# First gate and up pair of each feed-forward by plain products instead of the seven-product scheme

### Which function is being tuned?

```python
D_MODEL = 1024; D_FF = 2816; DEPTH = 2
def swiglu(x, wg, wu, wd):
    return (jax.nn.silu(x @ wg) * (x @ wu)) @ wd
def half_ffn_block(x, wg, wu, wd, g, b):
    return layer_norm(ALPHA * x + 0.5 * swiglu(x, wg, wu, wd), g, b)
def reference(...):
    for layer in range(DEPTH):
        xp = half_ffn_block(xp, *ffn1); xs = half_ffn_block(xs, *ffn1)
        # mixer A (layer 0) or B (layer 1), then a layer norm
        xp = half_ffn_block(xp, *ffn2); xs = half_ffn_block(xs, *ffn2)
```

### Which lines change?

The first pair of each feed-forward is computed by eight plain block products (`q` 0 to 7): gate first, both token halves at a time and both hidden columns, tile by tile (`gate_steps`), then up (`up_steps`). The seven-product scheme begins with the second pair, which now has the alternating order. Activation splits of the first four tiles are made for all 640 tokens; sums of the first pair's weights go away. Behind the norm ScalarE and VectorE run new sequences (`into_ffn`). The raw slots are free for the next loads when the plain weights are split. In the prologue the second half of the input is loaded ahead of the up weights, and the gate products of the first half stand between the input's transposes.

```diff
-    HEAD = 4 * RING
+    PLAIN = 2 * KH
+    HEAD = PLAIN + 2 * RING
+    PN = 2 * (DP - 1)
...
     def op_pair(kind, dp, j):
-        if dp == 0:
-            return 2 * FIRST.index(j) + kind
         if dp == 1:
-            return (2 + kind) * RING + j
+            return PLAIN + 2 * FIRST.index(j) + kind
...
         def x_block(x, k):
-            return x[:, 0, k, :] if k < KH else x[:, 1:3, k - KH, :]
+            return x[:, 0:7:6, k, :] if k < KH else x[:, 1:3, k - KH, :]
...
             for j in FIRST:
                 for kind in range(2):
-                    pair_step(kind, 0, j)
-            for kind in range(2):
-                for j in range(RING):
                     pair_step(kind, 1, j)
...
(ScalarE)
+            def plain_silu(f, col):
+                act.wait_ge(f_mm, OPS * f + 3 + col)
+                if f:
+                    act.wait_ge(h_done, h_no(f, 0))
+                nc.scalar.activation(sil[:, 2 * col:2 * col + 2, :], ps[:, 2 * col:2 * col + 2, 0:TH], ACT.Silu).then_inc(p_silu, 1)
+
+            def into_ffn(f):
+                high(f, 7)
+                high(f, 8)
+                plain_silu(f, 0)
+                plain_silu(f, 1)
+                high(f, 9)
+                high(f, 10)
+                high_diff(f, 0)
+                high(f, 11)
+                high_diff(f, 1)
+                high(f, 12)
+                high(f, 13)
+                high(f, 14)
...
(ScalarE, pair_step)
                     high(f, q + RING)
-                    if q in (0, 2, 4, 6):
-                        high_diff(f, q // 2)
+                    if q in (9, 11):
+                        high_diff(f, (q - 5) // 2)
+                    if q == 14:
+                        high_h(f, 0)
...
(VectorE, down: what came ahead of the norm)
-                sums(f, 0, 0)
                 def between():
-                    sums(f, 1, 0)
                     for q in range(3):
                         low(f, q)
...
(VectorE)
+            def plain_mul(f, col):
+                dve.wait_ge(p_silu, 2 * f + col + 1)
+                dve.wait_ge(f_mm, OPS * f + PLAIN - 1 + col)
...
+            def into_ffn(f, base):
+                if f == 0:
+                    dve.wait_ge(tab_built, 2)
+                low(f, 7)
+                diff(f, base, 0)
+                sums(f, 0, 1)
+                low(f, 8)
+                diff(f, base, 1)
+                low(f, 9)
+                low_diff(f, 0)
+                sums(f, 1, 1)
+                plain_mul(f, 0)
+                low(f, 10)
+                low(f, 11)
+                plain_mul(f, 1)
+                low(f, 12)
+                diff(f, base, 2)
+                low_diff(f, 1)
+                low(f, 13)
+                low(f, 14)
+                diff(f, base, 3)
...
(VectorE, pair_step)
-                    if q in (0, 2, 4, 6):
-                        low_diff(f, q // 2)
-                    if q in (1, 3, 5):
-                        diff(f, base, (q + 1) // 2)
+                    if q in (10, 12):
+                        low_diff(f, (q - 6) // 2)
+                    if q == 15:
+                        low_h(0)
...
(TensorE)
+            def gate_steps(f, base, h):
+                qs = (2 * h, 2 * h + 1)
+                for q in qs:
+                    pe.wait_ge(f_lo, OPS * f + q + 1)
+                for t in range(KH + 1):
+                    if t < KH:
+                        pe.wait_ge(xh_ready, base + KH * h + t + 1)
+                        for q in qs:
+                            for i, w in enumerate((high_of(q), low_of(q))):
+                                for c in range(2):
+                                    nc.tensor.matmul(ps[:, 2 * (q % 2) + c, 0:TH], w[:, t, :], x_half(xbh, KH * h + t, c),
+                                                     start=h == 0 and t == 0 and i == 0, stop=False)
+                    if t >= 1:
+                        k = t - 1
+                        pe.wait_ge(xl_ready, base + KH * h + k + 1)
+                        for q in qs:
+                            for c in range(2):
+                                mm = nc.tensor.matmul(ps[:, 2 * (q % 2) + c, 0:TH], high_of(q)[:, k, :], x_half(xbl, KH * h + k, c),
+                                                      start=False, stop=h == 1 and k == KH - 1)
+                            if k == KH - 1:
+                                mm.then_inc(f_mm, 1)
+
+            def up_steps(f):
+                if f:
+                    pe.wait_ge(scaled, KD * (NORM_OF[f - 1] + (2 if f % 2 else 1)))
+                for q in range(KH, PLAIN):
+                    pe.wait_ge(f_lo, OPS * f + q + 1)
+                    h = q % KH // 2
+                    for k in range(KH):
+                        for i, (w, x) in enumerate(((high_of(q), xbh), (high_of(q), xbl), (low_of(q), xbh))):
+                            for c in range(2):
+                                mm = nc.tensor.matmul(...)
+                    mm.then_inc(f_mm, 1)
...
+                if f:
+                    for h in range(2):
+                        gate_steps(f, base, h)
+                up_steps(f)
                 ffn_order(pair_step, down_step)
...
(SyncE)
-                    if j == 0 and load >= skip:
+                    if (j == 0 or dp == 0) and load >= skip:
                         space(load)
...
+                for kind in range(2):
+                    pair_step(kind, 0, 0)
                 ffn_order(pair_step, down_step)
```

More of the change, by code:

```diff
@@ L121, in snap_no, with h_no, slots_before @@
     def snap_no(f, kind, dp, i):
-        return (4 * 2 * DP) * f + (2 * i + kind if dp == 0 else 4 * pair_no(kind, dp) + i) + 1
+        return (4 * PN) * f + (2 * i + kind if dp == 1 else 4 * pair_no(kind, dp) + i) + 1
+    def h_no(f, dp):
+        return (DP - 1) * f + dp
+    def slots_before(q):
+        return q + RING * ((OPS - 1 - q) // RING)
     operand = {}
-    for dp in range(DP):
+    for q in range(PLAIN):
+        operand[q] = (q // KH, 0, (q % KH // 2, q % 2))
+    for dp in range(1, DP):
         for kind in range(2):
@@ L133, in hybrid_encoder_step @@
         operand[op_down(SETS - 1, d, True)] = (3, SETS - 1, d)
+    assert sorted(operand) == list(range(OPS))
     last_use = {}
@@ L260, in hybrid_encoder_step @@
         f_dn, f_c12a = sem("f_dn"), sem("f_c12a")
+        p_silu, p_mul = sem("p_silu"), sem("p_mul")
         t_done, th_ready, tl_ready = (sem(n) for n in ("t_done", "th_ready", "tl_ready"))
@@ L376, in sum_of @@
         def sum_of(f, kind, dp, i):
[L377 to L382, removed]
+            return blocks((su_buf if kind and dp == 1 else s_buf)[:, i, :])
         def weights_of(f, q):
@@ L389, in weights_of @@
                 return v[:, 4 * (a - 2):4 * (a - 2) + tiles_of(q), P * (j % 2):P * (j % 2 + 1)]
+            if x == 0:
+                return quarter_of(load_pair(a, 0), *j)
             if j in S_OF:
@@ L404, in x_block, with x_half @@
         def x_block(x, k):
-            return x[:, 0, k, :] if k < KH else x[:, 1:3, k - KH, :]
+            return x[:, 0:7:6, k, :] if k < KH else x[:, 1:3, k - KH, :]
+        def x_half(x, k, c):
+            return x_block(x, k)[:, c, :]
         def x_res(k):
-            return xres[:, k, 0:TH] if k < KH else two(xres[:, k, :])
+            return two(xres[:, k, :])
         def ffn_order(pair_step, down_step):
@@ L505, in _ @@
             sp.dma_start(lnraw[:, 1, :], io["ln_b"].rearrange("l j (k p) -> (l j k) p", p=P)).then_inc(ln_in, 16)
+            wg, wu = (io[w][0, 0].rearrange("(k p) c -> p k c", p=P)[:, :, 0:2 * P] for w in ("ffn_w_gate", "ffn_w_up"))
             for half in range(2):
@@ L509, in _ @@
                 sp.dma_start(xnat[:, TT - 1, c], io["x_sample"].rearrange("b t d -> (b t) d")[:, c]).then_inc(x_in[half], 16)
[L510 to L513, removed]
+                sp.dma_start(raw2[:, half, :].rearrange("p (k c) -> p k c", c=2 * P), (wg, wu)[half]).then_inc(f_raw[half], 16)
             sp.dma_start(rb[:, 0:2 * CLIP + 1], io["a_rel_bias"][0]).then_inc(tab_in, 16)
@@ L899, in high @@
                     act.wait_ge(f_raw[load_down(x, j) % 2], raw_count(f, load_down(x, j)))
-                elif j in S_OF:
-                    act.wait_ge(f_s, 4 * (2 * DP * f + pair_no(a, x)) + S_COUNT[S_OF[j]])
+                elif x and j in S_OF:
+                    act.wait_ge(f_s, 4 * (PN * f + pair_no(a, x)) + S_COUNT[S_OF[j]])
                 else:
@@ L906, in high @@
                 elif f == 2:
-                    act.wait_ge(f_mm, OPS * f - 5 + min(q, RING - 2))
+                    act.wait_ge(f_mm, OPS * (f - 1) + slots_before(q) + 1)
                 elif f and q < 3:
@@ L915, in high_diff @@
                 act.wait_ge(t_done, 4 * f + i + 1)
+                if i == 3:
+                    act.wait_ge(f_mm, OPS * f + KH + 2)
                 nc.scalar.activation(xbh[:, 3 + i, :, :], tt[:, i, :, :], ACT.Copy).then_inc(th_ready, 1)
@@ L920, in high_h @@
```

(117 more changed lines are left out.)

14 lines of the change are left out of this document (6 added, 8 removed).

### Where does the old version spend its time?

One profiled execution on the slowest core, in us unless ns is written; L12 is line 12 of the kernel. 1 busy time (PEld: TensorE's weight loads), 2 busy tenths in 40 slices (PEclk: granted clock), 3 DMA queues, 4 the chain that ended last, 5 costly groups with the idle time before them and its releaser, 6 DMA issues.

```text
span 2719.7 us, 47230 instructions
## 1 busy us (share of the span) xinstructions
PE 2579.7 (95%) x17816; PEld 2420.9 (89%) x17816; DVE 1717.0 (63%) x3029; ACT 1182.5 (43%) x2273; POOL 358.8 (13%) x406
## 2 busy tenths in 40 slices
PE   6999999999888899999989999999998898999998
PEld 6999998998557899999979999987785697999997
DVE  7666676112656866666786676763866578666666
ACT  5444443323542454444464444433245526444453
POOL 4000000433411200000010000003147221000000
PEclk9999999999999899999989999998999998999998
DMA  3323322233394132222212232121130621222221
GB/s 112 104 93 114 110 67 66 65 114 115 103 313 147 43 108 85 64 78 86 93 38 88 78 94 92 61 66 46 44 106 13 154 62 55 86 78 81 90 82 51
DMA packets 260221, 241.03 MB, mean 89 GB/s; under 512 B 13520, under 2 KB 234944, under 8 KB 260032
## 3 DMA queue, kind: packets, MB, share of 16 engines
q1 hardware_dynamic: 260032, 238.47, 28.6%
HBM read 223.46 MB, written 14.98 MB: 88 GB/s over the span
## 4 chain that ended last, share of the span: by engine, by line
PE 86%; issue 4%; ACT 4%; POOL 3%; DVE 2%; DMA 2%; SPq 0%; POOLq 0%; DVEq 0%; ACTq 0%
PE ps L1723 39%; PE ps L1733 23%; PE ps L1654 12%; PE ps L1664 2%; PE ps L1814 2%; PE ps L1827 1%; PE ps L1804 1%; POOL wl L732 1%; PE ps L1857 1%; PE ps L1887 1%; POOL xbl L755 1%; PE ps L1871 1%; PE ps L1778 1%; PE ps L1908 1%; DMA raw<-in_ffn_w_up 1%
## 5 line engine op out<-in xcount | busy, mean ns | idle before, releaser
L1723 PE MATMUL ps<-xbh,wh 128*128 128x320 f32 x1392 | 432.8, 311 | 18.2 <-issue 18.2
L1723 PE MATMUL ps<-xbl,wh 128*128 128x320 f32 x1392 | 432.0, 310 | 0.0
L1723 PE MATMUL ps<-xbh,wl 128*128 128x320 f32 x1392 | 431.3, 310 | 0.0
L1723 PE MATMUL ps<-xbl,whx 128*128 128x320 f32 x1008 | 311.7, 309 | 0.0
L1723 PE MATMUL ps<-xbh,whx 128*128 128x320 f32 x1008 | 311.6, 309 | 0.0
L1723 PE MATMUL ps<-xbh,wlx 128*128 128x320 f32 x1008 | 311.6, 309 | 0.0
L732 POOL TENSOR_TENSOR wl<-raw,wh 128x1024 fp32r<-128x1024 f32 x56 | 141.0, 2519 | 1155.6 <-ACT wh L873 1155.6
L1309 DVE SCALAR_TENSOR_TENSOR xres<-xres,ps 128x640 f32<-128x640 f32 x160 | 131.3, 820 | 240.9 <-PE ps L1733 240.9
L1723 PEld LDWEIGHTS ps<-xbh,wh 128*128 128x128 f32 x1392 | 264.7, 190 | 19.1 <-issue 19.1
L1723 PEld LDWEIGHTS ps<-xbl,wh 128*128 128x128 f32 x1392 | 264.6, 190 | 0.0
L1723 PEld LDWEIGHTS ps<-xbh,wl 128*128 128x128 f32 x1392 | 264.4, 190 | 0.0
(11 more groups left out here) (318 smaller groups left out, 5603.2 us busy)
## 6 DMA issues: line engine op xcount, KB each, us to landing
raw<-in_ffn_w_gate SPq DMA_DIRECT2D x44, 1024.0 KB, 5.4
raw<-in_ffn_w_up SPq DMA_DIRECT2D x44, 1024.0 KB, 5.4
raw<-in_ffn_w_down SPq DMA_DIRECT2D x64, 512.0 KB, 3.5
a_kc<-in_cache_a_k SPq DMA_DIRECT2D x16, 1024.0 KB, 5.8
a_vc<-in_cache_a_v SPq DMA_DIRECT2D x16, 1024.0 KB, 5.2
raw<-in_ffn_w_down SPq DMA_DIRECT2D x16, 768.0 KB, 4.2
raw<-in_a_w_in SPq DMA_DIRECT2D x24, 512.0 KB, 3.8
raw<-in_b_w_in SPq DMA_DIRECT2D x16, 512.0 KB, 3.8
```

Of the source, the lines that this page charges most:

```text
L1723: mm = nc.tensor.matmul(ps[:, bank, 0:TH], w[:, k, :], xb[:, x, k, :], start=starts and k == 0 and i == 0, stop=k == KH - 1 and i == 2, sk ...
```

### How long did it take before?

| | |
|---|---|
| time, median of 3 runs | 2721.99 us (2721.1 to 2727.05) |
| the profiled execution: its own time, its span | 2721.76 us, 2719.7 us |
| mean granted TensorE clock | 0.968 |
| TensorE matmul busy | 2579.7 us, 95%, 17816 instructions |
| VectorE busy | 1717.0 us, 63% |
| ScalarE busy | 1182.5 us, 43% |
| GpSimd busy | 358.8 us, 13% |
| chain that ended last | TensorE 86%, issue 4%, ScalarE 4%, GpSimd 3% |

### Did it help?

The kernel now needs 1.0% less time.

The kernel after takes 2696.14 us (median of 4 runs, 2687.22 to 2699.65) against 2722.49 us: a ratio of 0.9895, 95% interval 0.9867 to 0.9924, 26 us less. In a second set of runs it took 2692.44 us, ratio 0.9885 (0.9865 to 0.9905). The time lies just under the range that was forecast (2697 to 2718), and the gain is nearly twice the 15 us of the sum.

The account below looks back on a forecast made before the run. TensorE was taken to bound each feed-forward's start, waiting for the norm, then a gate load. Per feed-forward 61.7 us replaced 66.1; 13 us over three plus 2 us in the first gave 2707 us, range 2697 to 2718.

Parts of the forecast that it names:

- the 15 us of the sum: Whole kernel: 13 us less in three feed-forwards plus 2 us in the first, together 15 us, giving 2707 us.
- 24 more matmuls a feed-forward cost 3.5 us: First two pairs of each feed-forward: 192 matmuls for 168, at 0.1455 us each in a full stretch, adding 3.5 us.
- the load wait moves and does not vanish: Second pair, now interleaved: its last gate quarter is split just as late, and the third pair's gate load needs that slot.
- the sum for one stretch: Pair's start to end of second pair, second feed-forward: 66.1 us before, 61.7 us after, 4.4 us less.
- The low clock behind the load's idle: Matmuls right behind the load's idle: 1 us of low clock, put in the sums both before and after.
- The gate was given 18.2 us: First pair's 96 gate matmuls behind the norm: paced by low clock and GpSimd's eight splits (15.8 us), estimated 18.2 us.
- The idle was given 4 us: Second pair, after ten products: TensorE's wait for the third pair's gate load, about 4 us.
- One stretch of before: Second feed-forward before: 33.7 us to the idle's end, 31.4 us of products, 1 us of low clock, 66.1 us.
- The first feed-forward was given 2 us: First feed-forward: its gate starts between the input's transposes, for a gain of 2 us.
- The way to the other side: VectorE falls behind after the norm: idle grows from 4 to 10 us in every feed-forward, 2731 us; no separate chance given.

### Why the gain was nearly twice the forecast

**What made the gain.** The gate behind the norm takes both hidden columns and both token halves at each tile, 12 matmuls a tile. Before, only one product followed the first four tiles, 2 matmuls a tile, and 48 matmuls in all were spread over the eight. So TensorE stood idle between tiles and worked at 1.2 GHz for longer. These are three of its stops in the second feed-forward before:

```profile
924.55 0.63 PE L1714 MATMUL ps<-xbh,whx 128*128 128x320 f32 x1 [0.50 <-ACT xbh L1004]
...
936.10 0.41 PE L1718 MATMUL ps<-xbl,whx 128*128 128x320 f32 x1 [1.15 <-POOL xbl L755]
938.05 0.41 PE L1718 MATMUL ps<-xbl,whx 128*128 128x320 f32 x1 [1.53 <-POOL xbl L755]
```

Of the 26.5 us that the last three feed-forwards gained, 16.4 lie here: 27.0 us less of waiting and low clock, against 10.6 for 72 more matmuls. With that one order undone, one column behind the norm and the other after it, all else as in the changed kernel, the time was 2716.40 us against 2696.14, and the gate took 21.22 us in each of the last three feed-forwards in place of 15.9 to 16.9, 14.3 us more together. The other 10.0 of the 26.5 us came at the load wait: 3.6 us less of idle and 6.4 us less of low clock behind it.

**That 24 more matmuls a feed-forward cost 3.5 us, and that a pair's work is paced by TensorE:** right. A second pair without a stop takes 24.64 us for 168 matmuls, 0.1467 us each.

**That the load wait moves and does not vanish:** right. The prediction said that the alternating pair splits its last gate quarter so late that the next gate load comes late again. The idle turned up behind ten products of the second pair, 2.96, 3.41 and 2.95 us in the last three feed-forwards. With that transfer left out, TensorE had no idle in those stretches and the time fell to 2677.53 us.

**The step that failed: the sum for one stretch, from the first product to the third pair, 61.7 us after against 66.1 before, 4.4 us a feed-forward.** Measured are 58.55, 59.22 and 57.77 us after, against 66.76, 67.79 and 67.47 before: 8.8 us on average. Three terms were wrong; one of them, the gate's, had also a wrong limit.

- The low clock behind the load's idle was given 1 us on either side, so that it cancelled. It cost 1.4, 2.7 and 2.6 us before and 0.1 us after in each feed-forward: 2.1 us of the 4.4 that were missed. Before, the first matmul behind the idle took 0.60 us; after the change the granted clock behind the idles of 2.95 to 3.41 us stayed at 1.00. With the same load held back until the idle was 4.8 to 4.9 us, the low clock was there again, 6.6 us in three feed-forwards. The length alone does not decide, though: with the gate's columns one after the other the clock fell behind idles of 3.02 to 3.12 us, where it had not in the changed kernel. Why stays open.
- The gate was given 18.2 us, of a low clock and of eight GpSimd splits at 1.98 us, as if GpSimd paced it. It took 16.64, 16.86 and 15.87 us, 1.7 us less on average, and no matmul waited for a split: TensorE was busy through the whole gate, and what it took above the 14.1 us of 96 matmuls goes with a granted clock of 0.55 in its first 6 us. The splits came at 1.62 us each, behind ScalarE, whose two copies of a tile start 1.63 us apart. The 1.98 us of before were a mean of four: in the second feed-forward two splits took 1.6 us, and two that met VectorE's work 2.7 and 2.0. VectorE's activation difference took 2.21 us there and takes 1.48 alone. The change moves the first difference behind the splits. The Trainium skill, page "SBUF — State Buffer", section "SBUF: two separate sides", says that GpSimd and a VectorE operation with two SBUF inputs lock a shared port pair against each other. The trace agrees: the difference began at 932.43 us, 0.9 us before a split ended, and took 0.7 us longer; the split begun at 933.36, 1.3 us before the difference ended, took 1.1 us longer.
- The idle was given 4 us and came out at 2.95 to 3.41, 0.9 us less. In the second feed-forward the load was issued 3.4 us ahead of the idle (968.88 against 972.30) in place of 2.3 (950.04 against 952.31), and ScalarE went on 5.33 us after the issue in place of 5.76. VectorE's shorter differences may have brought the slot free earlier; that was not tried.
- One stretch of before, the second feed-forward's, stood for all; the third and fourth were 1.0 and 0.7 us longer. All of that is low clock behind the idle, as up to its end the three took 33.7, 33.5 and 33.2 us.

**The first feed-forward was given 2 us and lost 1.7** in this trace (its third pair starts at 86.84 us in place of 85.17; in a second trace at 84.49). Its gate starts 7.0 us earlier, but the stretch is 8.7 us longer. The gate starts at 19.62 us and not at an estimated 16.5 to 17, as VectorE's copies of the bias table now stand ahead of the low parts and wait for their transfer until 17.60 us. And the third pair's gate load, issued at 68.44, was used only at 76.07, 7.6 us later and not 5.3. The store of the bias table is issued right behind it (68.85); before, it stood behind a load that TensorE did not wait for. That the store caused the delay was not tried. Moving the copies back started the gate 1.3 us earlier and did not change the time measurably (2691.11 against 2692.44 us).

**The way to the other side,** that VectorE with its new sequence behind the norm falls behind, did not happen. It was the kernel before that had VectorE near the limit: with its load wait taken out, 9.1 of 18.2 us of idle stayed, on VectorE's activation differences, and only 13 us were gained. The changed sequence leaves the last two of the four differences to the second pair, and with the load wait taken out of the changed kernel no such idle was found.

### What carries over to other kernels?

Behind a producer that hands over tiles at a fixed pace, give TensorE more than one tile time of matmuls per tile, even at the price of a scheme that saves products: here 3.5 us more work a feed-forward bought 9.0 us less of waiting and low clock. Take durations for the new order from rows in which the operation runs alone, if the new order takes its neighbour away. When one wait is removed from a path, look for the next just below it: half of an idle that one load seemed to explain stayed without the load. And do not let a term cancel because it stands on both sides: the low clock behind the idle, put at 1 us before and after, was 2.2 us on average before and 0.1 after.

### What did the runs show of the hardware?

- A 128 x 128 by 320 matmul starts every 0.1467 us at 2.4 GHz (24.64 us for 168) and every 0.267 us at 1.2 GHz (the pairs of the gate's first rows start 0.53 us apart). The Trainium skill, page "TensorE: Matmul & The Clock Gate", section "Wait — 56ns, not 53.3ns?", gives for back-to-back matmuls columns over clock, plus 2.5 ns at the high clock; worked out from that for 320 columns, an estimate of 266.7 and 135.8 ns. The low clock agrees; at the high clock the measurement is 8% above it and decides.
- Behind TensorE's idles of 4.04 to 5.27 us at a load the clock was at 1.2 GHz each time, and behind 1.68 and 2.53 us it was not. In between both were seen: it stayed at 2.4 GHz behind nine idles of 2.89 to 3.41 us in three traces of the changed kernel, one of them with the table copies later; it fell behind 3.02, 3.11 and 3.12 us with the gate's columns one after the other, behind 3.21 us in the kernel before without its load, and behind 3.61 us. What decides there stays open.
- GpSimd's splits of a 128x640 tile took 1.6 us alone and up to 2.7 us beside VectorE's 128x1280 difference; the difference took 2.21 us beside them and 1.48 alone.
